# A hybrid decoder block on Trainium2: another order of each engine's work in the four token blocks

## The chip, the cores and the metric

One Trainium2 chip, the same program on 8 cores, each with its own part of the data. A time is device microseconds of the slowest core. In a core, TensorE (PE) multiplies, VectorE (DVE), ScalarE (ACT) and GpSimd (POOL) work elementwise, SyncE (SP) and POOL start most transfers. Each engine runs its own instruction list strictly in order and waits on semaphores of the others.

## The reference

One layer of a decoder trunk, for a prompt (2048 tokens and 16 meta tokens for each core) and 16 sample tokens for each core:

```python
h    = layer_norm(x)                                  # input norm
p    = h @ w_in                                       # x-branch | gate | q | k | v | output gate | low rank
u    = causal_conv4(x_lru); r, i = sigmoid(block_diag(u))
a    = exp(-8 * r * softplus(-lam)); xin = sqrt(1 - a*a) * i * u
hs   = scan(hs * a + xin);  y_lru = hs * gelu(g_lru)
# gated linear attention, 4 heads, chunk by chunk:
o    = masked(q k^T, decay) v + (q exp(b)) S;  S = exp(b_last) S + k^T v
y_gla = rmsnorm(o) * gn_g * silu(g_gla)
h1   = layer_norm(alpha * h + concat(y_lru, y_gla) @ w_out)
y    = layer_norm(alpha * h1 + (silu(h1 @ wg) * (h1 @ wu)) @ wd)
```

The sample tokens do one step of the same recurrences from given states; their attention state (16 x 4 x 64 x 128) is decayed, gets k v added, and is written out.

## The kernel before, in words

The prompt's 2048 tokens are worked in NB = 4 blocks n = 0 to 3 of 512 tokens, each of four tiles of 128 tokens and four attention chunks g = 4n + i. Then comes a long stretch of feed-forward matmuls (up and gate projections, then the down projection), from about 604 us to the end. Before block 0 the first five tiles are normalised and transposed.

Every engine's list is written out by hand: `sync_prog`, `pool_prog`, `pe_prog`, `act_prog` and `dve_prog` hold helper functions and then a loop `for n in range(NB)` which calls them in the order in which the engine runs them. There is no planner. A helper waits with `w.wait_ge(*at(...))` for named marks of other engines and raises its own. PE's results go to PSUM banks; `room(...)` hands out five banks in turn and waits until the bank's last holder has been evicted (the mark `ev`), so the order of calls also decides who waits for whose eviction.

The helpers that matter (p = 4(n-1), "L 0" is the input norm, "L 1" the norm behind the output projection):

- PE: `gates(n,c)` (L833) gate matmuls of channel group c from the cast `ub(n,c)`; `tokmajor` (L796) v and output gate sg; `T(L,t)` (L806) transposes a tile that ACT has cast; `wout(u)` (L823) output projection of tile u of the block before; `score`, `Pm` (L885), `o_mm` (L904 to L924) the attention of a chunk; `yt(g)` (L933) transposes its result; `samp_o` (L943) the sample's read-out; `fgu` (L957) a feed-forward unit of 16 matmuls, which `fill(n, where)` inserts in blocks 2 and 3 only.
- ACT: `cast(L,t)` (L1148), `evT` (L1157), `tanh`, `decay`, `root` (L1291, L1293), `silu(g)` (L1306), `square(g)` (L1316) of a chunk's output, `state(g)` (L1330) writes the state's copy Sb, `gelu`, `fsilu` (L1359), and in block 0 the evictions of vm, vs and ktm (L1428 to L1433).
- DVE: `stats` (L1528) and `fin` (L1560, L1563) of a LayerNorm, `evT` (L1541), `mix` (L1549) adds the output projection to the residual, `conv` (L1619), `qk` (L1634, L1646) evicts q and k, `a2`, `lscan` (L1688), `mask(g)` (L1732), `statev(g)` (L1718, L1723), `osg(g)` (L1746), `rsum(g)` (L1740), `ytev(g)` (L1751), `yl` (L1700).
- POOL: `rstd` (L584, L587), `ub` (L636), `xmul` (L641), `ytk(g)` (L655 to L664) makes the y token tile, `samp_decay(hp)` (L673) multiplies the sample state by its decay, `samp_kv(hp, half)` (L680, L685) adds k v, and `load_at` issues the feed-forward weight loads (L620), each of which waits for the last use of its buffer.
- SP: loads x tiles, spills h to memory and reloads it as the residual, loads and stores the sample state `s_hTf` (L414, L432), all in one written order.

## Time and profile before

| what | value |
|---|---|
| median of 3 runs | 942.65 us (940.81 to 1051.14) |
| profiled execution, its own time | 941.55 us |
| its span, slowest core (5) | 939.7 us; the others 927.1 to 935.6 |
| PE matmul busy | 807.0 us, 86% of the span |
| DVE, ACT, POOL busy | 529.8, 314.1, 272.6 us |
| granted TensorE clock, core 5 | 0.932 on average |
| chain that ended last | PE 67%, DVE 12%, issue 6%, DMA 5%, ACT 5%, POOL 2% |

How to read it: the busy share is an average over stages. PE is nearly solid in the second half and has gaps in the first two blocks, where the chain changes hands between PE, DVE, ACT, POOL and transfers. The granted clock is the share of full speed (2.4 GHz) that PE was given.

### The profile page before, as it was taken

How to read it: one execution, taken by the hardware profiler on the slowest of the kernel's cores; microseconds unless marked ns; L12 is line 12 of the kernel's file. 1: busy time of each engine (PE TensorE's matmuls, PEld its weight loads, DVE VectorE, ACT ScalarE, POOL GpSimd, SP SyncE). 2: the span in 40 equal slices, each digit the busy share in tenths (PEclk: the TensorE clock that was granted, in tenths of full speed). 3: DMA queues.
4: the chain of work that ended last, by engine and by line, in shares of the span. 5: the costliest groups of instructions: out<-in, count | busy, mean ns of one | idle time of the engine just before them, and what ended most of it. 6: DMA issues, size and time to landing. Idle time of an engine off the chain costs nothing.

```text
span 939.7 us, 13170 instructions; the slowest of 8 cores (927.1 to 939.7 us)
## 1 busy us (share of the span) xinstructions
PE 807.0 (86%) x4360; PEld 375.7 (40%) x4360; DVE 529.8 (56%) x776; ACT 314.1 (33%) x525; POOL 272.6 (29%) x347
## 2 busy tenths in 40 slices
PE   0685777986669978999999989999999999999993
PEld 0332332532225433444444444444444444444441
DVE  6586778886694765566465546522122225656564
ACT  1357235462342632563372351221212101111111
POOL 4423543153541232411142221110110004343343
PEclk9998788887878989999999999999999999999997
DMA  7996531323454555470636672499963252232211
GB/s 203 186 209 126 137 119 40 104 77 97 127 134 102 138 115 134 125 143 17 143 90 135 131 163 67 138 201 185 182 110 68 45 179 92 92 113 93 90 66 46
DMA packets 50625, 111.84 MB, mean 119 GB/s; under 512 B 7472, under 2 KB 25600, under 8 KB 50048
## 3 DMA queue, kind: packets, MB, share of 16 engines
q0 software_dynamic: 11744, 40.60, 26.3%
q1 hardware_dynamic: 33488, 65.56, 22.1%
q10 hardware_dynamic: 5328, 4.85, 1.6%
q8 instruction: 36, 0.59, 0.2%
q14 instruction: 29, 0.24, 0.1%
HBM read 119.05 MB, written 32.61 MB: 161 GB/s over the span
## 4 chain that ended last, share of the span: by engine, by line
PE 67%; DVE 12%; issue 6%; DMA 5%; ACT 5%; POOL 2%; SPq 1%; DVEq 0%; ACTq 0%; POOLq 0%
PE ps L957 32%; PE ps L1134 17%; PE ps L823 5%; PE ps L796 5%; PE ps L791 4%; DVE s_U L1619 2%; DMA s_wgu<-wgu 2%; DMA s_hTf<-sg 1%; PE ps L806 1%; DVE s_bst L1528 1%; DMA s_b<-ln_in_b 1%; PE ps L943 1%; ACT s_hb L1148 1%; DVE s_X L1560 1%; DMA h_d<-s_Rr 1%
## 5 line engine op out<-in xcount | busy, mean ns | idle before, releaser
L957 PE MATMUL ps<-s_hT,s_wgu 128*128 128x512 bf16 (+1 forms) x1760 | 328.2, 343 | 17.0 <-DMA s_wgu<-wgu 6.8
L957 PEld LDWEIGHTS ps<-s_hT,s_wgu 128*128 128x128 bf16 x1760 | 147.5, 99 | 188.8 <-issue 32.1
L1134 PE MATMUL ps<-s_wd,s_gT 128*128 128x512 bf16 (+1 forms) x748 | 161.8, 379 | 1.4 <-DVE s_gT L1765 1.4
L1359 ACT ACTIVATE s_stmp<-ps 128x512 f32<-128x512 f32 (+1 forms) x110 | 56.5, 514 | 197.7 <-PE ps L957 141.6
L1765 DVE TENSOR_TENSOR s_gT<-s_stmp,ps 128x512 bf16<-128x512 f32 (+1 forms) x73 | 38.8, 531 | 133.8 <-PE ps L957 124.2
L791 PE MATMUL ps<-s_hT,s_win 128*128 128x512 bf16 (+3 forms) x488 | 105.6, 371 | 4.3 <-DVE s_qbd L1641 1.7
L1134 PEld LDWEIGHTS ps<-s_wd,s_gT 128*128 128x128 bf16 (+1 forms) x748 | 72.6, 97 | 90.2 <-issue 2.4
L620 POOL DMA_DIRECT2D s_wgu<-wgu x52 | 29.4, 565 | 213.2 <-PE ps L957 156.8
L1502 ACT ACTIVATE s_dres<-s_dres,s_rs 128x512 f32<-128x512 f32 (+1 forms) x34 | 25.8, 806 | 141.7 <-POOL s_rs L769 141.7
L823 PE MATMUL ps<-s_wo,s_hT 128*128 128x512 bf16 (+1 forms) x272 | 68.8, 411 | 0.2
L796 PE MATMUL ps<-s_win,s_hT 128*128 128x512 bf16 (+1 forms) x272 | 68.0, 406 | 0.0
L791 PEld LDWEIGHTS ps<-s_hT,s_win 128*128 128x128 bf16 (+1 forms) x488 | 43.2, 101 | 59.4 <-issue 20.7
L1765 DVE TENSOR_TENSOR s_gst<-s_stmp,ps 128x512 bf16<-128x512 f32 x37 | 25.4, 686 | 62.6 <-PE ps L957 46.6
L806 PE MATMUL ps<-s_identb,s_hb 128*128 128x128 bf16 (+2 forms) x272 | 23.1, 234 | 40.7 <-ACT s_hb L1148 40.7
L584 POOL TENSOR_SCALAR s_rs<-s_mv 128x1 f32<-128x1 f32 (+2 forms) x34 | 14.2, 419 | 130.7 <-DVE s_mv L1531 130.6
L1954 DVE TENSOR_TENSOR s_dres<-s_dres,s_g 128x512 f32<-128x512 f32 (+1 forms) x17 | 19.6, 1155 | 55.3 <-ACT s_dres L1502 55.3
L1619 DVE SCALAR_TENSOR_TENSOR s_U<-s_XL,s_pvec,s_U 128x512 f32<-128x512 f32 (+1 forms) x48 | 43.3, 901 | 4.1 <-DVE s_U L1619 0.5
L823 PEld LDWEIGHTS ps<-s_wo,s_hT 128*128 128x128 bf16 (+1 forms) x272 | 28.0, 105 | 36.5 <-issue 11.2
L796 PEld LDWEIGHTS ps<-s_win,s_hT 128*128 128x128 bf16 (+1 forms) x272 | 26.3, 102 | 32.5 <-issue 7.8
L636 POOL CAST s_UB<-s_U 128x512 bf16<-128x512 f32 (+1 forms) x16 | 17.9, 1127 | 73.6 <-DVE s_U L1619 28.1
L806 PEld LDWEIGHTS ps<-s_identb,s_hb 128*128 128x128 bf16 (+2 forms) x272 | 18.8, 106 | 47.8 <-issue 43.6
L1549 DVE SCALAR_TENSOR_TENSOR s_Rr<-s_Rr,ps 128x512 f32<-128x512 f32 (+1 forms) x32 | 21.6, 684 | 24.4 <-PE ps L823 19.9
(164 smaller groups left out, 996.6 us busy)
## 6 DMA issues: line engine op xcount, KB each, us to landing
s_wgu<-wgu POOLq DMA_DIRECT2D x52, 512.0 KB, 7.0
h_d<-s_Rr SPq DMA_DIRECT2D x17, 512.0 KB, 5.5
s_dres<-h_d SPq DMA_DIRECT2D x16, 512.0 KB, 3.8
y_p<-s_dres SPq DMA_DIRECT2D x32, 256.0 KB, 2.2
h_d<-s_X SPq DMA_DIRECT2D x15, 512.0 KB, 2.8
s_Rr<-h_d SPq DMA_DIRECT2D x15, 512.0 KB, 4.3
s_X<-xp SPq DMA_DIRECT2D x14, 512.0 KB, 5.0
s_wd<-wd POOLq DMA_DIRECT2D x11, 512.0 KB, 13.5
```

The source lines that it names most:

```text
L620: e.dma_start(out=wgu[:, x, :, :, :].rearrange("p g k c -> p (g k c)"), in_=wgu_in[f]).then_inc(*land("ld_f%d" % x, "wgu", l))
L791: t = e.matmul(out, lhsT=wt[:, k, m0:m0 + m], rhs=hT[:, k, cols], start=(k == 0), stop=(k == 7))
L796: t = e.matmul(out, lhsT=hT[:, k, c0:c0 + m], rhs=wt[:, k, :], start=(k == 0), stop=(k == 7))
L806: i = e.transpose(out=pb[:, 128 * k:128 * k + P], in_=src[:P, 128 * k:128 * k + 128], identity=identb[:P, :P])
L823: t = e.matmul(ps[0:P, b, :], lhsT=hT[:, k, col:col + P], rhs=wo[:, k, 512 * half:512 * half + 512], start=(k == 0), stop=(k == 7))
L957: m = e.matmul(ps[:, b, 0:N], lhsT=wgu[:, x, g, k, :], rhs=hT[:, k, c0:c0 + N], start=(k == 0), stop=(k == 7))
L1134: t = e.matmul(ps[0:P, b, :], lhsT=gT[:, f, c0:c0 + P], rhs=wd[:, f, 512 * half:512 * half + 512], start=(f == 0), stop=(f == NF - 1))
L1359: e.activation(out=stmp[:, 0:N], in_=ps[:, M.bank("gu", f, t, 0), 0:N], func=AF.Silu).then_inc(*up("act_done", "ev", "gu", f, t, 0))
L1502: e.activation(out=t[:, cs], in_=t[:, cs], func=AF.Identity, scale=rs[:P, x, 0:1], bias=rs[:P, x, 1:2]).then_inc(*up("act_done", "nm2", ix ...
L1549: e.scalar_tensor_tensor(out=s[:P, cs], in0=s[:P, cs], scalar=ALPHA, in1=ps[0:P, M.bank("wo", u, half), :], op0=ALU.mult, op1=ALU.add).the ...
L1619: e.scalar_tensor_tensor(out=Uv, in0=XL[:, x, s0 - 16 + j:s0 - 16 + j + 544 - s0], scalar=CW(c, j), in1=Uv, op0=ALU.mult, op1=ALU.add).the ...
L1765: e.tensor_tensor(out=gst[:, u % 2, :] if inner else gT[:, f, o0:o0 + N], in0=stmp[:, 0:N], in1=ps[:, M.bank("gu", f, t, 1), 0:N], op=ALU. ...
```

## The change

Only the order of calls in the loops over the blocks changes (of four engines); no helper is altered and none is called more or less often. SP's list stays.

```diff
@@ pool_prog, block loop
-            if n == 0:
-                samp_decay(0)
             ytk(4 * n + 1)
...
-            if n == 1:
-                samp_decay(1)
...
             ytk(4 * n + 3)
             load_at(n, "y3")
-            if n == 0:
-                samp_kv(0, 0)
-            if n == 1:
-                samp_kv(1, 0)
+            if nx and n < 2:
+                samp_decay(n)
+                samp_kv(n, 0)
@@ pe_prog
             gates(n, 0)
-            gates(n, 1)
             if n >= 1:
                 wout(p)
+            gates(n, 1)
...
                 if n == 0 and i == 0:
+                    Pm(-1)
                     b = room("sgs")
...
-                if n == 0 and i == 0:
-                    Pm(-1)
                 Pm(4 * n + i)
...
                 if i == 3:
+                    if n >= 1:
+                        wout(p + 3)
                     yt(4 * n + 1)
-                    if nx:
-                        T(0, t_of(n + 1, 2))
             if n >= 1:
-                wout(p + 3)
                 T(1, p + 1)
...
                 if c == 1:
+                    if nx:
+                        T(0, t_of(n + 1, 2))
                     yt(4 * n + 2)
@@ act_prog
             for c in range(4):
                 decay(n, c)
+            if n == 0:
+                (evictions of vm, vs, ktm, from behind the casts)
             root(n, 0)
             root(n, 1)
+            if n == 0:
+                state(0)
...
             for i in range(4):
                 g = 4 * n + i
+                if i >= 1:
+                    square(g - 1)
                 silu(g)
-                if n == 0 and i == 0:
-                    state(0)
...
                 if g < 15:
                     state(g + 1)
-                if i >= 1:
-                    square(g - 1)
...
-                if i == 3:
-                    if nx:
-                        cast(0, t_of(n + 1, 2))
-                        evA(0, t_of(n + 1, 2))
...
             if n >= 1:
                 evA(1, p + 1)
+            if nx:
+                cast(0, t_of(n + 1, 2))
             gelu(n, 1)
             fill(n, "gg1")
             if nx:
+                evA(0, t_of(n + 1, 2))
                 cast(0, t_of(n + 1, 3))
@@ dve_prog
             conv(n, 2)
+            qk(n, 0)
+            conv(n, 3)
+            if n >= 2:
+                evV(1, p - 1)
+            qk(n, 1)
             if nx:
                 stats(0, t_of(n + 1, 0))
-            qk(n, 0)
-            conv(n, 3)
-            qk(n, 1)
-            if n >= 2:
-                evV(1, p - 1)
-            if nx:
-                fin(0, t_of(n + 1, 0))
             fill(n, "k")
             if n >= 1:
                 mix(p)
+            if nx:
+                fin(0, t_of(n + 1, 0))
...
             if n >= 1:
                 mix(p + 1)
+            fill(n, "w1")
+            if n == 0:
+                statev(-1)
+            if n < 2:
+                mask(4 * n)
+                statev(4 * n)
             a2(n, 2)
             a2(n, 3)
-            fill(n, "w1")
+            if n >= 2:
+                fill(n, "a0")
+                mask(4 * n)
+                statev(4 * n)
             lscan(n, 0)
             lscan(n, 1)
...
             for i in range(4):
                 g = 4 * n + i
-                fill(n, "a%d" % i)
-                if g == 0:
-                    statev(-1)
-                mask(g)
-                statev(g)
+                if i >= 1:
+                    fill(n, "a%d" % i)
+                    mask(g)
+                    statev(g)
                 if i == 0:
                     lscan(n, 2)
                     lscan(n, 3)
-                    if n >= 1:
-                        fin(1, p + 1)
                 else:
                     osg(g - 1)
                     rsum(g - 1)
+                if i == 1 and n >= 1:
+                    fin(1, p + 1)
...
                 if i == 3:
-                    ytev(g - 2)
                     if nx:
                         stats(0, t_of(n + 1, 3))
-                        evV(0, t_of(n + 1, 2))
                     if n >= 1:
                         mix(p + 3)
+                    ytev(g - 2)
             osg(4 * n + 3)
             rsum(4 * n + 3)
+            if nx:
+                fin(0, t_of(n + 1, 3))
             yl(n, 0)
...
-            if nx:
-                fin(0, t_of(n + 1, 3))
...
             fill(n, "gg1")
+            if nx:
+                evV(0, t_of(n + 1, 2))
             ytev(4 * n + 2)
```

## Rows read from the trace of the kernel before

**Rows 1.** Busy time by stretch, core 5. Stretch and length, busy PE, weight loads, DVE, ACT, POOL, clock, DMA.

```profile
34.50:81.90 47.40, 42.05 (x244) 18.77 (x244) 35.76 (x81) 23.58 (x62) 7.11 (x8) 0.93 1.02 193
81.90:94.00 12.10, 1.65 (x41) 1.36 (x40) 6.72 (x10) 10.93 (x17) 6.89 (x6) 0.61 0.33 82
94.00:135.00 41.00, 30.36 (x190) 14.14 (x186) 27.76 (x43) 13.48 (x26) 20.86 (x21) 0.74 0.45 117
135.00:165.00 30.00, 21.74 (x81) 8.41 (x82) 26.54 (x34) 13.64 (x31) 11.08 (x10) 0.86 0.24 71
165.00:193.00 28.00, 27.81 (x140) 13.60 (x138) 22.15 (x31) 14.20 (x20) 6.54 (x8) 0.85 0.37 113
193.00:225.00 32.00, 19.10 (x113) 9.85 (x114) 27.84 (x40) 14.25 (x24) 15.93 (x18) 0.73 0.18 50
225.00:249.50 24.50, 15.21 (x82) 6.93 (x80) 14.85 (x19) 7.08 (x9) 11.66 (x13) 0.85 0.66 171
249.50:412.00 162.50, 140.80 (x703) 64.88 (x702) 103.55 (x144) 70.73 (x111) 48.60 (x64) 0.90 0.55 123
412.00:604.00 192.00, 184.66 (x948) 85.58 (x948) 114.39 (x163) 80.66 (x120) 44.38 (x57) 0.99 0.46 108
```

**Rows 2.** Waits of PE, 34 to 604 us: total, times, longest.

```profile
PE ps L933 <- POOL s_ytok L664: 15.7, 4, 6.6
PE ps L806 <- ACT s_hb L1148: 12.1, 5, 3.6
```

**Rows 3.** Order of time, ACT and DVE: start, duration, instruction, [idle before <-releaser].

```profile
86.39 0.57 ACT L1428 ACTIVATE s_pk<-ps 16x512 bf16<-16x512 f32 x1
...
93.18 0.47 DVE L1718 COPY s_Stmp<-ps 128x128 f32<-128x128 f32 x2
...
100.15 0.69 DVE L1732 TENSOR_TENSOR s_scm<-ps,s_tri 128x512 bf16<-128x512 f32 x1 [1.58 <-PE ps L904]
```

**Rows 4.** Order of time: the sample decay on POOL, and DVE and PE near it.

```profile
108.65 4.73 POOL L673 TENSOR_TENSOR s_hTf<-s_hTf,s_ess 128x1024 f32<-128x1024 f32 x2 [1.23 <-DMA s_hTf<-sg]
...
111.73 2.73 DVE L1563 SCALAR_TENSOR_TENSOR s_X<-s_X,s_rs,s_b 128x1024 f32<-128x1024 f32 x1
...
130.75 1.28 DVE L1563 SCALAR_TENSOR_TENSOR s_X<-s_X,s_rs,s_b 128x1024 f32<-128x1024 f32 x1
...
240.29 4.25 POOL L673 TENSOR_TENSOR s_hTf<-s_hTf,s_ess 128x1024 f32<-128x1024 f32 x2 [10.08 <-DMA s_hTf<-sg]
...
248.94 0.59 PE L933 MATMUL ps<-s_identb,s_ytok 128*128 128x128 bf16 x4 [6.56 <-POOL s_ytok L664]
```

**Rows 5.** The chain that ended last: start, us, what; transfers ahead of the second decay.

```profile
225.81 7.37 DMA h_d<-s_Rr
...
234.26 5.90 DMA s_hTf<-sg
```

**Rows 6.** Order of time, DVE and PE in block 1.

```profile
157.35 1.28 DVE L1528 BATCH_NORM_STATS2 s_bst<-s_X 128x6 f32<-128x512 f32 x2
...
164.18 0.59 PE L833 MATMUL ps<-s_UB,s_gw 128*128 128x512 bf16 x1 [3.19 <-DVE s_qT L1634]
...
196.65 0.27 PE L904 MATMUL ps<-s_qT,s_kT 64*128 64x128 bf16 x2 [3.76 <-DVE s_scm L1732]
...
219.83 0.59 PE L933 MATMUL ps<-s_identb,s_ytok 128*128 128x128 bf16 x4 [3.54 <-POOL s_ytok L664]
...
224.03 1.01 PE L806 MATMUL ps<-s_identb,s_hb 128*128 128x128 bf16 x8 [3.62 <-ACT s_hb L1148]
```

**Rows 7.** Order of time, DVE: three convolution steps beside kv, and three later.

```profile
151.61 5.82 DVE L1619 SCALAR_TENSOR_TENSOR s_U<-s_XL,s_pvec,s_U 128x512 f32<-128x512 f32 x3
...
160.82 2.62 DVE L1619 SCALAR_TENSOR_TENSOR s_U<-s_XL,s_pvec,s_U 128x512 f32<-128x512 f32 x3
```

**Rows 8.** Order of time, PE in block 2.

```profile
274.14 1.18 PE L833 MATMUL ps<-s_UB,s_gw 128*128 128x512 bf16 x2 [4.77 <-DVE s_qT L1634]
...
341.39 4.92 PE L957 MATMUL ps<-s_hT,s_wgu 128*128 128x512 bf16 x16 [4.96 <-ACT s_osq L1316]
```

More of the change, by code:

```diff
@@ L1412, in act_prog @@
                 decay(n, c)
+            if n == 0:
+                w.wait_ge(*at("mm", "vm"))
+                e.activation(out=vm, in_=ps[0:16, M.bank("vm"), :], func=AF.Copy).then_inc(*up("act_done", "ev", "vm"))
+                w.wait_ge(*at("mm", "vs"))
+                e.activation(out=vs, in_=ps[64:80, M.bank("vs"), :], func=AF.Copy).then_inc(*up("act_done", "ev", "vs"))
+                M.same(("vs",), ("ev", "vs"))
+                w.wait_ge(*at("mm", "ktm"))
+                e.activation(out=ktm, in_=ps[0:16, M.bank("ktm"), :].bitcast(BF16)[:, 0:256], func=AF.Copy).then_inc(
+                    *up("act_done", "ev", "ktm"))
             root(n, 0)
             root(n, 1)
+            if n == 0:
+                state(0)
             if n == 2:
@@ L1425, in act_prog @@
                 cast(1, p)
-            if n == 0:
-                w.wait_ge(*at("mm", "vm"))
-                e.activation(out=vm, in_=ps[0:16, M.bank("vm"), :], func=AF.Copy).then_inc(*up("act_done", "ev", "vm"))
-                w.wait_ge(*at("mm", "vs"))
-                e.activation(out=vs, in_=ps[64:80, M.bank("vs"), :], func=AF.Copy).then_inc(*up("act_done", "ev", "vs"))
-                M.same(("vs",), ("ev", "vs"))
-                w.wait_ge(*at("mm", "ktm"))
-                e.activation(out=ktm, in_=ps[0:16, M.bank("ktm"), :].bitcast(BF16)[:, 0:256], func=AF.Copy).then_inc(
-                    *up("act_done", "ev", "ktm"))
             fill(n, "w1")
```

## The prediction

> **What bounds the kernel now.** I first read the busy time by stretch, cut at the kernel's own blocks [rows 1]. PE holds the kernel: from 412 us on it is busy for 184.66 of 192.00 us, and nothing that the change touches can win much there. The first two blocks are another matter. Block 0 (34.5 to 135 us) has PE busy 42.05 + 1.65 + 30.36 = 74.1 of 100.5 us, block 1 (135 to 249.5 us) 21.74 + 27.81 + 19.10 + 15.21 = 83.9 of 114.5 us, and some of that busy time runs at the lower of PE's two clocks (a granted clock of 0.61 to 0.86 in the sparse stretches is a mixture of 1.2 and 2.4 GHz). Together PE idles 57 us there, in block 2 another 21.7 us.
>
> Then the waits of PE [rows 2]: they are many and short, and none is one engine's throughput. PE waits for y tokens of POOL, for casts of ACT, for the q eviction of DVE, for the state copy. DVE is the second bound: in block 1 it is busy 26.54 + 22.15 + 27.84 + 14.85 = 91.4 of 114.5 us [rows 1]. So block 1 can't fall by more than about 23 us by reordering, and block 0 (DVE 35.76 + 6.72 + 27.76 = 70.2, PE 74.1 of 100.5) by no more than about 26.
>
> Last I read the engines in order of time around the largest waits [rows 3 to 8].
>
> **The change part by part.** No instruction is added or dropped, so each part costs what it makes wait and brings the wait that it ends.
>
> *Block 0, the first chunk.* ACT evicts vm, vs and ktm only at 86.39 us, behind two roots and a cast; PE needs those banks for sgs and Pm(-1), and DVE copies the first state at 93.18 us [rows 3]. In this 12.1 us PE works for 1.65 us [rows 1]. New: the evictions follow decay(0,3), Pm(-1) stands ahead of sgs, and the state copy, mask(0) and statev(0) come right after a2(0,1). PE is then ready some 11 us sooner. But mask(1) still follows the four scans on DVE, and these follow root, xmul and a2, which this change leaves in their order. Followed, scan 3 ends near 92.5 us, so mask(1) starts there and not at 100.15 us [rows 3]: 7.6 us, of which 1.5 us is the stats pair that no longer stands ahead of qk (its like in block 1 takes 1.28 us and an aggregate [rows 6]).
>
> *Block 0, the chunk loop.* Samp_decay(0) stands ahead of ytk(1) on POOL: 4.73 us, with 1.23 us of waiting for its load, and the LayerNorm instruction of DVE beside it takes 2.73 us, where its like in a quieter stretch takes 1.28 [rows 4]. The y tokens hold silu(3), and the square that osg waits for was queued behind that silu and behind the state. New: square stands ahead of silu, decay is behind all four ytk. In 94 to 135 us DVE is busy 27.76 of 41.0 us [rows 1], so 13.2 us is idle. My walk closes 10 of them; I take 8, since latencies between engines stay, and give back 1.5 for the decay that now runs beside yl and the next block's convolution. Sum of block 0: 7.6 + 8 - 1.5 = 14 us (bounds: 6, if only the first part holds, and 18, if the walk holds whole).
>
> *Block 1.* (a) Stats behind qk: both q evictions 1.5 us sooner; PE waited for each; the second wait, 3.19 us, is shown [rows 6]. (b) wout(p) between the gates: its first half needs only the bank of k(0), so it fills that 3.19 us; its second half and gates(1) then wait for k(1). Gates(1) come some 2 us after their old place relative to the q eviction, hidden by the two halves of mix on DVE. (c) mask(4) ahead of a2(2) and the scans ends PE's wait of 3.76 us at 196.65 [rows 6]. a2(2) is 1.2 us later, which root(2) shows, but DVE has its work meanwhile. (d) wout(p+3) ahead of yt, and the transpose of the next block later: PE's waits for y tokens and for casts, 3.54 and 3.62 us [rows 6], parts of the totals in [rows 2]. (e) decay(1) waits 10.08 us for its load and holds ytk(7) behind it; PE waits 6.56 us at 248.94 [rows 4]. With the decay last, ytk(7) runs as soon as its sum is there. The PE waits named are 3.2 + 3.8 + 3.5 + 3.6 + 6.6 = 20.7 us, with the first q eviction nearly 24; DVE's bound is 23. I take 17 + 1 for the clock: PE's transposes and projections in 193 to 225 us run at a granted clock of 0.73 [rows 1], less 1 for DVE beside decay and kv: 17 us (bounds 8 and 23).
>
> *POOL's queue at the edge of blocks 1 and 2.* Decay(1) and kv(1,0) now stand together ahead of the wgu loads and of ub(2,0) and ub(2,1), which gates(2) need. The load of S(1,1) hangs on a chain of SP: h_d spill 7.37 us, load_r, the load itself 5.90 us, landed at 240.2 [rows 5]. All of it hangs on fin(0,11) of DVE. In my walk S lands about 5 us after ytk(7) would allow decay to start, and decay plus kv (4.25 us [rows 4], and kv, two instructions over the same size, estimated alike) end some 4 us ahead of need: gates(2,0) run 24.6 us after the block's start (274.14 [rows 8] less 249.5). Cost 0; each us beyond that margin is lost whole.
>
> *Block 2.* Gates and wout win about 1 us. `fill(w1)` now stands ahead of a2(2) and a2(3), so DVE waits for a silu of ACT first: about 1.4 us on root(2), the scans and hlast, behind which POOL issues the wgu load that PE waits 4.96 us for [rows 8] (the row names osq; the load landed last). Square ahead of silu puts the fill's silu behind o_mm: up to 0.8 us. Stats ahead of ytev give back 0.7. Sum 0 (bounds -4 and +3).
>
> *Block 3.* evV ahead of qk(1) releases T's bank 1.3 us sooner; the rest is covered by PE's dense work (184.66 of 192.00 us). Sum +1 (0 and 3). From 604 us on: 0.
>
> **Sum.** 14 + 17 + 0 + 1 = 32 us. The profiled execution took 941.55 us (span 939.7 on the slowest core); its time less 32 is 909.5, and as the median of the runs is 942.65, 1.1 above, I say 910 us.
>
> **Rivals.**
> 1. *The port and DVE as bound.* Decay and kv run beside DVE's convolution, the work that paces each block's head: three steps took 5.82 us beside kv and 2.62 without much beside them [rows 7], 3.2 us for two POOL instructions. If all moved decay time (4.73 + 4.25) is laid on DVE's path, and 6 us of the latencies that I closed stay, the gain is 32 - 9 - 6 = 17 to 20 us: about 923. For: [rows 4, 7]. Against: the same instructions already blocked DVE where they stood. The Trainium skill ("SBUF — State Buffer", Who interferes with whom) says that a DVE instruction with two SBUF inputs and a GpSimd instruction that reads SBUF exclude each other for their whole length; the trace agrees in direction (2.73 us), and the mask, which reads PSUM and one tile, stayed at 0.69 us.
> 2. *The gain goes into block 2's wgu waits.* Two buffers, loads issued in POOL's order behind ytk. If the order of w1 and square costs its bound, and the edge of block 2 stalls for 5 us, 32 - 9 = 23: about 919.
> 3. *No change (within 2%).* SP's chain of spills and loads, in order, sets the blocks' pace: if S(1,1) lands where it did (240.2), decay and kv end at 249 and ub(2,1) at 252; block 2 could then start only some 10 us sooner and block 0's gain is absorbed. Gain 5 to 15: about 932. Against: its links start with fin of DVE, which moves with the rest.
> 4. *Slower.* The same stall made worse: S(1,1) or the rows of vbx land so late that POOL, with ub, rstd, xmul and the wgu loads queued behind, stops. Each us is one us; it decides only from about 4 + 32 us of lateness, and slower by 2% needs 19 more. Nothing in [rows 5] is near that: about 962.
>
> **How the numbers follow.** As forecast (gain 27 to 44): 0.56; rivals 1 and 2 (gain 19 to 27): 0.26; rival 3: 0.15; slower: 0.03. Two per cent of 942.65 is 18.9 us, about what a measurement of this kernel tells from no change. Faster by over that: 0.56 + 0.26 less 0.02 for the edge = 0.80; within: 0.17; slower: 0.03. The range for 8 in 10 goes down to 897, where both blocks give the whole of their bounds (18 + 23 + 3 + 3 = 47 would be 896), and up to 926, past rivals 1 and 2; rival 3 and slower are mostly left out.
>
> **What would show it.** Right: block 1's projections start near 119 to 121 us and block 2's near 217 to 222; the wait for s_Stmp and that for s_pk are gone, the wait for s_ytok falls from 15.7 to under 5 us; POOL's decay waits for its load after all four ytk; the stretch after 412 (old) keeps its length. PE's clock in block 1 rises above 0.82. Wrong: DVE rows of L1619 near 1.9 us each beside L673 with PE waiting for ub (rival 1); longer waits for s_wgu (rival 2); PE waiting for s_UB behind POOL's decay at the edge of block 2 (rivals 3 and 4).

## The result, and the profile after

The changed kernel takes 926.93 us (median of 4 runs, 926.52 to 929.83) where the kernel before takes 942.66: a ratio of 0.9846, 95% interval 0.9817 to 0.9875, so 1.5% faster. The forecast was 910 us with a range up to 926. The direction was right; the gain is 15.7 us where 32 were forecast, a little under half, and the time lies 0.9 us outside the range.

The profiled execution took 926.52 us; its span is 924.6 us on the slowest core, 7 (939.7 us before, core 5). The first view is the busy time by stretch of core 7, cut at the blocks (columns as in [rows 1]):

```profile
34.00:81.00 47.00, 39.81 (x239) 18.12 (x240) 34.80 (x80) 24.46 (x68) 6.80 (x9) 0.93 1.04 187
81.00:88.00 7.00, 6.26 (x70) 3.31 (x68) 3.89 (x9) 5.71 (x8) 2.67 (x2) 1.00 0.62 129
88.00:129.50 41.50, 29.57 (x180) 13.23 (x180) 35.09 (x55) 19.46 (x35) 28.15 (x26) 0.79 0.57 163
129.50:143.50 14.00, 13.98 (x45) 5.39 (x46) 10.69 (x12) 7.73 (x18) 4.60 (x4) 0.76 0.21 56
143.50:180.00 36.50, 31.15 (x142) 16.57 (x140) 30.23 (x40) 14.88 (x22) 8.86 (x10) 0.81 0.27 79
180.00:233.00 53.00, 40.36 (x230) 18.45 (x227) 45.06 (x66) 24.95 (x38) 28.37 (x30) 0.90 0.34 94
233.00:291.00 58.00, 46.58 (x219) 21.79 (x219) 44.06 (x52) 22.27 (x42) 25.05 (x21) 0.88 0.56 127
291.00:397.00 106.00, 90.22 (x469) 41.19 (x467) 60.91 (x91) 48.88 (x69) 33.78 (x46) 0.94 0.62 130
397.00:589.00 192.00, 186.03 (x948) 86.19 (x948) 112.52 (x162) 80.55 (x119) 44.91 (x56) 0.98 0.46 107
```

The dead stretch of block 0, 1.65 us of PE in 12.1 us [rows 1], is gone (PE is busy for 6.26 of 7.00 us there). Block 1 is shorter, but its head, 129.5 to 180 us, has PE at a granted clock of 0.76 and 0.81, and block 2 (233 to 397 us) now takes 164 us. The waits of PE from 34 to 604 us, core 7 (total, times, longest; the view of [rows 2]):

```profile
PE ps L952 <- DMA s_wgu<-wgu: 12.3, 3, 5.9
PE ps L801 <- ACT s_hb L1143: 5.7, 4, 2.4
PE ps L818 <- DVE s_hT L1535: 5.4, 1, 5.4
PE ps L899 <- DVE s_scm L1726: 4.7, 1, 4.7
PE ps L828 <- DVE s_qT L1628: 4.3, 2, 2.2
PE ps L838 <- DVE s_pk L1582: 3.8, 2, 2.8
PE ps L828 <- ACT s_vtok L1294: 2.6, 1, 2.6
```

(The lines moved by five on PE and ACT and by six on DVE: L801 is the old L806, L1613 the old L1619, L1694 the old L1700.) The waits for y tokens, 15.7 us before [rows 2], have left the list's head, and those for casts halved (12.1 to 5.7). The wait for v tokens is new. The one for s_pk, the input of the z projection, has grown: at the edge of blocks 0 and 1 it is 2.78 us on every core, where three cores of the kernel before waited 1.4 us and the others 0 to 0.3. The one for hT stands in block 2, ahead of the output projection; before, the gates there waited 4.4 us for the same copy.

Since all experiments below differ in where a block's time goes, one table holds them. A block's length runs from the start of its z matmul to that of the next block's, in the profiled execution, as median over the 8 cores (z of block 0 starts near 40 us in all). "Sum" is blocks 0 to 2; from block 3's z to the end every kernel takes 526 to 528 us. Time and ratio are those of the timed runs; each ratio is against runs of the kernel before on the same chip.

| kernel | block 0 | block 1 | block 2 | sum | median us | ratio (95%) |
|---|---|---|---|---|---|---|
| before | 98.5 | 112.7 | 154.6 | 365.8 | 942.66 | |
| changed | 86.8 | 103.0 | 163.5 | 353.3 | 926.93 | 0.985 (0.982 to 0.988) |
| e1 blocks 2, 3 in old order | 87.3 | 103.4 | 159.9 | 350.6 | 926.27 | 0.984 (0.981 to 0.988) |
| e2 sample decay at old place | 92.2 | 116.1 | 155.9 | 364.2 | 938.74 | 0.999 (0.996 to 1.002) |
| e3 before, sample move alone | 96.3 | 108.0 | 158.7 | 363.0 | 936.46 | 0.996 (0.994 to 0.998) |
| e4 second sample half later | 86.8 | 102.5 | 162.0 | 351.3 | 931.25 | 0.989 (0.985 to 0.994) |
| e5 state loaded early | 88.0 | 103.5 | 158.6 | 350.1 | 921.44 | 0.980 (0.978 to 0.982) |
| e6 block 2's end in old order | 87.1 | 103.0 | 160.1 | 350.2 | 927.73 | 0.987 (0.985 to 0.990) |
| e7 = e5 + e6 | 87.2 | 103.5 | 155.5 | 346.2 | 922.07 | 0.980 (0.978 to 0.983) |
| e8 changed, second half's work cut | 87.6 | 102.5 | 153.6 | 343.7 | 918.83 | 0.978 (0.976 to 0.980) |
| e9 changed, both halves' work cut | 84.0 | 95.6 | 153.5 | 333.1 | 910.83 | 0.970 (0.966 to 0.975) |
| e10 before, both halves' work cut | 95.4 | 105.4 | 152.0 | 352.8 | 926.51 | 0.987 (0.985 to 0.988) |
| e11 = e5, decay ahead of two ytk | 86.7 | 103.0 | 157.5 | 347.2 | 923.07 | 0.982 (0.981 to 0.984) |
| e12 block 1's head in old order | 86.7 | 103.5 | 163.6 | 353.8 | 930.16 | 0.991 (0.989 to 0.993) |
| e13 = e5, v copy ahead of cast | 86.3 | 103.5 | 157.0 | 346.8 | 923.71 | 0.982 (0.979 to 0.984) |
| e14 = e5, z later in block 1 | 87.3 | 101.2 | 157.8 | 346.3 | 922.82 | 0.980 (0.976 to 0.983) |
| e15 = e13 + e14 | 86.6 | 100.3 | 157.6 | 344.5 | 919.10 | 0.977 (0.975 to 0.980) |
| e16 = e15 + e6 | 87.0 | 100.9 | 154.9 | 342.8 | 918.37 | 0.976 (0.973 to 0.980) |

(In the profiled executions of e1, e2, e4 and e9 two cores of one die ran at a granted clock of 0.918 to 0.930: e9's blocks are medians of the other six cores, and by such medians e4's block 2 would be 160.6 and e2's blocks 91.3, 116.3 and 155.6, while of e9's four timed runs the two without such cores took 906.74 and 907.67 us.)

So blocks 0 and 1 gave 11.7 and 9.7 us, block 2 took 8.9 back, and the rest did nothing. Blocks 1 and 2 fall into a head, from z to the first P matmul (the state's product with the first chunk's v), and a tail, from there to the next z. Medians of the same cores, in us:

| kernel | head 1 | tail 1 | head 2 | tail 2 |
|---|---|---|---|---|
| before | 49.2 | 63.5 | 68.1 | 86.5 |
| changed | 52.0 | 50.8 | 71.7 | 91.7 |
| e1 | 52.3 | 50.8 | 72.9 | 87.0 |
| e3 | 49.1 | 58.9 | 70.9 | 87.8 |
| e5 | 51.7 | 51.9 | 67.1 | 91.5 |
| e6 | 51.8 | 51.2 | 71.9 | 88.2 |
| e8 | 51.9 | 50.8 | 62.0 | 92.0 |
| e9 | 45.0 | 50.6 | 62.0 | 91.4 |
| e10 | 46.1 | 59.3 | 64.9 | 87.0 |
| e12 | 51.7 | 51.7 | 71.8 | 91.8 |

### The profile page after: what moved, and what is told of

Read it like the earlier page. It is cut to its first block, busy times and chain, and to the rows that moved or that the text cites. A ratio compares the mean times of both kernels' runs of the same rounds, so it can differ in the third digit from the quotient of the medians.

```text
span 924.6 us, 13171 instructions; the slowest of 8 cores (914.1 to 924.6 us)
## 1 busy us (share of the span) xinstructions
PE 807.6 (87%) x4360; PEld 376.3 (41%) x4360; DVE 527.4 (57%) x776; ACT 314.0 (34%) x525; POOL 282.6 (31%) x347
## 4 chain that ended last, share of the span: by engine, by line
PE 67%; DVE 12%; DMA 6%; issue 6%; ACT 5%; POOL 2%; DVEq 0%; ACTq 0%; SPq 0%; POOLq 0%
PE ps L952 31%; PE ps L1129 18%; PE ps L786 5%; PE ps L791 5%; PE ps L818 4%; DMA s_win<-w_in 3%; DVE s_U L1613 2%; DMA s_wgu<-wgu 2%; DVE s_bst L1522 1%; PE ps L938 1%; PE ps L801 1%; DMA s_b<-ln_in_b 1%; DVE s_X L1554 1%; DVE s_Rr L1554 1%; DMA h_d<-s_Rr 1%
## 5 line engine op out<-in xcount | busy, mean ns | idle before, releaser
L952 PE MATMUL ps<-s_hT,s_wgu 128*128 128x512 bf16 (+1 forms) x1760 | 327.7, 343 | 18.0 <-DMA s_wgu<-wgu 12.3
L786 PE MATMUL ps<-s_hT,s_win 128*128 128x512 bf16 (+3 forms) x488 | 108.5, 378 | 11.6 <-DMA s_win<-w_in 3.7
L818 PE MATMUL ps<-s_wo,s_hT 128*128 128x512 bf16 (+1 forms) x272 | 65.9, 398 | 6.0 <-DVE s_hT L1535 5.4
L801 PE MATMUL ps<-s_identb,s_hb 128*128 128x128 bf16 (+2 forms) x272 | 22.2, 229 | 35.9 <-ACT s_hb L1143 34.3
L1613 DVE SCALAR_TENSOR_TENSOR s_U<-s_XL,s_pvec,s_U 128x512 f32<-128x512 f32 (+1 forms) x48 | 44.8, 934 | 3.8
L758 POOL TENSOR_SCALAR s_rs<-s_mv 128x1 f32<-128x1 f32 (+1 forms) x17 | 3.8, 221 | 107.6 <-DVE s_mv L1952 107.6
L641 POOL TENSOR_TENSOR s_U<-s_U,s_S 128x512 f32<-128x512 f32 (+1 forms) x16 | 23.4, 1466 | 42.1 <-ACT s_S L1288 35.5
L801 PEld LDWEIGHTS ps<-s_identb,s_hb 128*128 128x128 bf16 (+2 forms) x272 | 18.1, 104 | 43.1 <-issue 39.5
## 6 DMA issues: line engine op xcount, KB each, us to landing
s_wd<-wd POOLq DMA_DIRECT2D x11, 512.0 KB, 14.3
```

The source lines that it names most:

```text
L641: e.tensor_tensor(out=U[:, c, lo(n):544], in0=U[:, c, lo(n):544], in1=S[:, c % 2, lo(n):544], op=ALU.mult).then_inc(*up("pool_done", "X", ...
L786: t = e.matmul(out, lhsT=wt[:, k, m0:m0 + m], rhs=hT[:, k, cols], start=(k == 0), stop=(k == 7))
L801: i = e.transpose(out=pb[:, 128 * k:128 * k + P], in_=src[:P, 128 * k:128 * k + 128], identity=identb[:P, :P])
L818: t = e.matmul(ps[0:P, b, :], lhsT=hT[:, k, col:col + P], rhs=wo[:, k, 512 * half:512 * half + 512], start=(k == 0), stop=(k == 7))
L952: m = e.matmul(ps[:, b, 0:N], lhsT=wgu[:, x, g, k, :], rhs=hT[:, k, c0:c0 + N], start=(k == 0), stop=(k == 7))
L1613: e.scalar_tensor_tensor(out=Uv, in0=XL[:, x, s0 - 16 + j:s0 - 16 + j + 544 - s0], scalar=CW(c, j), in1=Uv, op0=ALU.mult, op1=ALU.add).the ...
```

## The experiments

**First question: why is block 2 longer?** Two theories. A: the sample work (decay and products, about 9 us of POOL for each half) now stands beside DVE's convolutions at a block's head, and DVE is held. B: the new order inside blocks 2 and 3, where feed-forward fills are mixed in, is itself worse.

*e1*: `if n in (0, 1)` around every new order of PE, ACT and DVE, the old order for n = 2 and 3; the sample move stays.

> The changed kernel with the orders of before in blocks 2 and 3 (all engines); the new orders in blocks 0 and 1 and the late sample decay of both halves stay. Block 2, from its z matmul to that of block 3, took 154.6 us before and 163.5 changed. Theory A (the late sample decay and its products, now beside VectorE's convolutions of block 2, cost the 8.9 us): block 2 stays at 160 to 164, total 924 to 928. Theory B (the new order inside blocks 2 and 3, which was made for blocks 0 and 1 and here runs among the feed-forward fills, costs it): block 2 back at 154 to 156, total 917 to 920. If both have a share, block 2 near 158 to 159, the head (z to the first v) still 3 to 4 us late and the tail back.

Block 2 fell by 3.6 us, with its head no sooner (first P matmul 72.9 us after z, 71.7 in the changed kernel) and its end sooner; block 3 and what follows lost 1.0, and the time didn't move. So B holds the tail of block 2: 91.7 us against 86.5 before, and 87.0 with the old order. It does not hold the head, which grew by 3.6 us.

*e2*: the reverse, POOL's sample decay and products back at their old places in the changed kernel; *e3*: only that move, on the kernel before.

```diff
@@ e3 on before, pool_prog (e2 undoes the same in the changed kernel)
-            if n == 0: samp_decay(0)      # ahead of ytk(4n+1)
-            if n == 1: samp_decay(1)      # ahead of ytk(4n+3)
...
+            if n < 2:                     # behind ytk(4n+3)
+                samp_decay(n)
+                samp_kv(n, 0)
```

> The changed kernel with the sample decay of both halves at its old place on GpSimd's queue. Theory A: block 2 falls to 155 to 159, and blocks 0 and 1 give back what the decay's move gave them (one decay of 4.7 us in block 0, so 2 to 5 us); total 921 to 926. Theory B: block 2 stays at 162 to 164; total 929 to 932 by what blocks 0 and 1 give back.

> The kernel before with the sample decay's move alone. Theory A: block 2 grows from 154.6 to 160 or more, blocks 0 and 1 gain 2 to 5 us; total 943 to 947. Theory B: block 2 stays at 154 to 156; total 937 to 941.

Both say A for block 2: with the decay at its old place it takes 155.9 us instead of 163.5, and on the kernel before the move alone lengthens it from 154.6 to 158.7, between what the two theories expected. The totals missed in both, 938.74 us where 921 to 932 stood and 936.46 where A said 943 to 947. The miss of e2 is the larger finding: without the sample move the whole change is worth nothing (ratio 0.999), since block 1 is 116.1 us, 3.4 longer than before. POOL and PE in e2, core 5, in order of time:

```profile
234.53 3.75 POOL L673 TENSOR_TENSOR s_hTf<-s_hTf,s_ess 128x1024 f32<-128x1024 f32 x2 [17.30 <-DMA s_hTf<-sg]
```

```profile
242.11 0.59 PE L933 MATMUL ps<-s_identb,s_ytok 128*128 128x128 bf16 x4 [11.86 <-POOL s_ytok L664]
```

The load of the second state lands where SP's list lets it. When the other parts bring block 1's end forward, POOL only waits longer for it, 17.30 us instead of 10.08 [rows 4, the same core], ytk(7) stands behind, and PE waits 11.86 us instead of 6.56 [rows 4]. So the parts are not additive: the sample move is worth 2.8 us alone (365.8 to 363.0) and 10.9 us on top of the rest (364.2 to 353.3).

*e4*: the second half's decay and first products behind `ub(2,1)`, its last behind `ub(2,3)`.

> The changed kernel with the second sample half's decay and products put later still, behind the sums of the second and of the fourth group in block 2, so that they don't run beside the convolutions. Theory A: the convolutions beside them are back at about 2.5 us for each (4.4 us for three of them now), the head of block 2 is 3 us sooner; total 922 to 924. Theory B: block 2 within 1 us of 163.5, total 926 to 928.

No gain in time. The twelve convolution steps of block 2's head (lines of DVE from 4 us ahead of block 2's z to 62 us behind it, core 7; busy, mean ns), in order: e4, the changed kernel, e5, the kernel before, and e8, which leaves the second half's sample work out:

```profile
L1618 DVE SCALAR_TENSOR_TENSOR s_U<-s_XL,s_pvec,s_U 128x512 f32<-128x512 f32 x12 | 14.6, 1219 | 1.2
```

```profile
L1613 DVE SCALAR_TENSOR_TENSOR s_U<-s_XL,s_pvec,s_U 128x512 f32<-128x512 f32 x12 | 14.3, 1189 | 1.2
```

```profile
L1613 DVE SCALAR_TENSOR_TENSOR s_U<-s_XL,s_pvec,s_U 128x512 f32<-128x512 f32 x12 | 12.4, 1031 | 1.2
```

```profile
L1619 DVE SCALAR_TENSOR_TENSOR s_U<-s_XL,s_pvec,s_U 128x512 f32<-128x512 f32 x12 | 12.5, 1043 | 1.6 <-DVE s_U L1619 0.5
```

```profile
L1615 DVE SCALAR_TENSOR_TENSOR s_U<-s_XL,s_pvec,s_U 128x512 f32<-128x512 f32 x12 | 9.2, 764 | 1.3
```

Block 2 is 1.5 us shorter in the median, the time is not: later is no better. The work only meets other convolution steps (14.6 us against 14.3), and then a normalization. The expected 2.5 us for each group did not come.

**Second question: is it the place beside the convolutions?** First the collision itself, changed kernel, core 7, order of time at the start of block 2, POOL and then DVE:

```profile
233.65 4.68 POOL L673 TENSOR_TENSOR s_hTf<-s_hTf,s_ess 128x1024 f32<-128x1024 f32 x2 [10.43 <-DMA s_hTf<-sg]
238.29 2.08 POOL L680 TENSOR_TENSOR s_vbx<-s_vbx,s_ks 128x1024 f32<-128x1024 f32 x1
240.51 2.62 POOL L685 TENSOR_TENSOR s_hTf<-s_hTf,s_vbx 128x1024 f32<-128x1024 f32 x1
```

```profile
236.48 2.13 DVE L1605 TENSOR_SCALAR s_U<-s_XL,s_pvec 128x512 f32<-128x512 f32 x1
238.71 5.81 DVE L1613 SCALAR_TENSOR_TENSOR s_U<-s_XL,s_pvec,s_U 128x512 f32<-128x512 f32 x3
...
246.45 2.46 DVE L1613 SCALAR_TENSOR_TENSOR s_U<-s_XL,s_pvec,s_U 128x512 f32<-128x512 f32 x3
```

Three steps take 2.46 us alone and 5.81 beside POOL. POOL was ready at 223.2 and waited 10.43 us for the load; this wait put the work beside the convolutions. *e5* takes the wait away and *e6* asks for B's part at the block's end alone; *e7* does both, and *e8* cuts the second half's work to one of 128 columns.

```diff
@@ e5, sync_prog
         load_vb(1, 0)
+        load_S(1, 0)
+        load_S(1, 1)
         spill_h(11)
         load_x(13)
-        load_S(1, 0)
         spill_h1(1)
         load_r(4)
-        load_S(1, 1)
@@ e8, samp_decay and samp_kv, for hp == 1
-  in0=Sx(half)
+  in0=Sx(half)[:, :, 0:1]
```

> The changed kernel with one edit on SyncE's queue: the four loads of the second sample half's state are issued ahead of the 11th spill, some 35 us sooner (they were issued at 218.6 and 226.3 us of the changed kernel and held the decay on GpSimd from 223.2 to 233.65). Theory A: the decay and its first products run at 223 to 233 us, beside VectorE's copies out of PSUM, so the first convolutions of block 2 are back near 0.65 and 1.03 us each (2.1 and 1.5 to 2.2 in the changed kernel); block 2 falls from 163.5 to 158 to 161, total 921 to 924. Theory B: block 2 stays at 162 to 164, total 926 to 928.

> The changed kernel with the order at a block's end (third and fourth group: output projection, transposes, normalization of the next block's tiles) as before in block 2 alone; the rest stays. Theory B in its narrow form (it is this part of the order that costs 3.6 us between the first and the second transposed group of block 2, 20.0 us against 16.4 before, and 2.6 us in the wait for the copy of the next block's third tile at 377.5): block 2 at 160 to 161, total 922 to 924. Theory A alone: block 2 at 163 to 164, total 926 to 928. If it is another part of the order that costs (the scores' fills, the squares), the same.

> Both of the two edits together. If A and B are separate costs and add up: block 2 at 154 to 158, total 917 to 921. If one hides behind the other: no better than the better of the two.

> The changed kernel with the second sample half's decay and products on GpSimd cut to one of 128 columns (the sample state of those heads isn't computed; all waits and transfers stay). This takes away all that this work can do to VectorE. Theory A: all convolutions of block 2 are back at 0.65 and 1.03 us, the first gates of block 2 come 3 to 4 us after its z matmul sooner, its first scores 5 to 7 us sooner (71.7 now); block 2 at 156 to 159, total 919 to 922. Theory B, and the rival that the head of block 2 is late since it starts sooner than its transfers: block 2 at 162 to 164, total 925 to 928.

e5 did what A asked, and the time followed: 921.44 us. POOL and DVE in e5, core 7:

```profile
217.46 4.20 POOL L673 TENSOR_TENSOR s_hTf<-s_hTf,s_ess 128x1024 f32<-128x1024 f32 x2
...
242.36 2.63 POOL L685 TENSOR_TENSOR s_hTf<-s_hTf,s_vbx 128x1024 f32<-128x1024 f32 x1
```

```profile
231.80 2.46 DVE L1613 SCALAR_TENSOR_TENSOR s_U<-s_XL,s_pvec,s_U 128x512 f32<-128x512 f32 x3
...
240.57 5.83 DVE L1613 SCALAR_TENSOR_TENSOR s_U<-s_XL,s_pvec,s_U 128x512 f32<-128x512 f32 x3
```

The decay runs ahead of the block and the first convolution is clean; the last products still hit a later group (5.83 us). The twelve steps are back at what the kernel before had (12.4 against 12.5 us), and so is block 2's head, 67.1 us against 68.1. e8, without the second half's work, brings block 2 to 153.6 us, 9.9 less, though it too waits for the load:

```profile
227.64 0.97 POOL L674 TENSOR_TENSOR s_hTf<-s_hTf,s_ess 128x8 f32<-128x8 f32 x2 [11.03 <-DMA s_hTf<-sg]
```

```profile
229.10 2.46 DVE L1615 SCALAR_TENSOR_TENSOR s_U<-s_XL,s_pvec,s_U 128x512 f32<-128x512 f32 x3
```

So the rival that the head of block 2 is late because its transfers are is out, and A is shown for the head: 62.0 us without the work, 71.7 with it. The tail stays at 92.0 us, so it is not A's. e6 confirms B for 3.4 us of block 2, all of them in the tail (91.7 to 88.2): the old order has no wait like this of the changed kernel, for a copy that the change moved behind a fill:

```profile
377.53 1.67 PE L952 MATMUL ps<-s_hT,s_wgu 128*128 128x512 bf16 x7 [2.58 <-DVE s_hT L1535]
```

Yet its time stayed at 927.73 us: in the profiled executions the median core ended 1.4 us sooner (917.8 against 919.2) and the slowest 0.7. e7 against e5 repeats it: 3.1 us less in block 2, the same time. What moves the median core by 3 us need not move the slowest: in e7 the slowest core, 3, has a block 2 of 161.7 us where the median is 155.5. I did not find why that core kept it.

*e11* put the decay of the second half ahead of ytk(6), into 5 us in which POOL idled.

> The changed kernel with the early load of the second half's state (921.4 us) and, on top, the decay of that half between the second and the third group's tokens of block 1, where GpSimd idled 5 us (207.9 to 213.0 us), ahead of the last two. Theory A: the products move forward by the decay's 4.5 us, and less of them stands beside the convolutions; total 918 to 921. If the decay there holds the third group's tokens: 922 to 925.

923.07 us at 0.982: no gain over e5 (0.980). Block 2 lost another 1.1 us, the slowest core nothing.

**Third question: is the rest of the shortfall the sample work too?** e9 and e10 cut both halves' work in both kernels, which leaves the order alone.

> The changed kernel with the decay and products of both sample halves on GpSimd cut to one of 128 columns (the sample state isn't computed). Beside the run with only the second half cut (918.8 us, block 0 87.6, block 1 102.5, block 2 153.6), it shows what the first half costs at the edge of blocks 0 and 1. Theory A (the sample work is paid for where it stands beside VectorE's instructions with two SBUF inputs): block 0 and 1 together 4 to 8 us shorter, total 911 to 915. If the first half is hidden (it runs from 121.9 to 131 us, largely beside PSUM readers): 917 to 919.

> The kernel before with the same cut of both halves. Its difference to the changed kernel with the cut is what the order alone is worth, without the sample work. Theory A alone (the order brings its 32 us and the sample work takes half of it back): 24 to 32 us between the two, so this kernel at 937 to 941. If the forecast of the order was itself too high (block 1's waits of TensorE were not all on the path): 10 to 18 us between the two, this kernel at 926 to 931.

Here A as the only cause falls. Without sample work the order is worth 352.8 - 333.1 = 19.7 us in blocks 0 to 2 (ratio 0.970 against 0.987, about 15 us in the timed medians, 19 by e9's two shorter runs), not 32. The sample work costs 13.0 us in the kernel before (3.1, 7.3 and 2.6 in blocks 0, 1 and 2) and 20.2 us in the changed one (2.8, 7.4 and 10.0): the difference of 7.2 is block 2's 7.4, less 0.3 in block 0. So of the 32 us, 12.3 don't come from the order when the sample work is gone, and 7.4 were paid in block 2 for where that work stands.

Two sums hide opposites. In block 2 the order alone, e10 to e9, shortens the head by 2.9 us (64.9 to 62.0) and lengthens the tail by 4.4 (87.0 to 91.4). In block 1 the equal costs of 7.3 and 7.4 us are not the same cost: in the kernel before 4.2 of them lie in the tail (63.5 against 59.3), where ytk(7) stood behind the decay, and 3.1 in the head; in the changed kernel 0.2 lie in the tail and 7.0 in the head (52.0 against 45.0). So the moved decay did free ytk(7), and block 1's head gave it back.

**Fourth question: where did block 1's share go?** Its first P matmul comes 52.0 us behind z, where it came 49.2 before, although two waits for q are shorter. *e12* gives back the old order of that head alone (statistics ahead of qk, both gates ahead of the output projection).

> The changed kernel with the order of the head of block 1 alone as before: statistics of the next tile ahead of the q evictions, normalization right behind the k evictions, output projection behind both gates. The prediction gave this part 3 to 4 us of block 1 (the second q wait of 3.19 us and 1.5 us sooner evictions). If so: block 1 from 103.0 to 106 to 107, total 929 to 931. If the head is paced by VectorE and by TensorE's clock, so that only the place of the wait changed: block 1 at 102 to 104, total 926 to 928.

P at 51.7 us: the head's order is worth nothing to block 1 (103.5 against 103.0). The 930.16 us lie higher than the 926.93 of the changed kernel; block 3 and what follows took 528.1 us against 526.2, and what ties that to block 1's head stays open.

PE's rows show what the head holds. Changed kernel, core 7, edge of blocks 0 and 1, POOL, DVE and PE:

```profile
121.87 4.20 POOL L673 TENSOR_TENSOR s_hTf<-s_hTf,s_ess 128x1024 f32<-128x1024 f32 x2
...
128.51 2.35 POOL L685 TENSOR_TENSOR s_hTf<-s_hTf,s_vbx 128x1024 f32<-128x1024 f32 x1
```

```profile
120.92 0.68 DVE L1535 COPY s_hT<-ps 128x1024 bf16<-128x1024 bf16 x1
121.52 0.68 DVE L1745 TENSOR_TENSOR s_hT<-ps,s_pvec 128x512 bf16<-128x512 bf16 x1
122.12 4.50 DVE L1694 TENSOR_TENSOR s_hT<-s_A,s_hT 128x512 bf16<-128x512 f32 x2
126.54 0.68 DVE L1745 TENSOR_TENSOR s_hT<-ps,s_pvec 128x512 bf16<-128x512 bf16 x1
127.14 1.52 DVE L1906 TENSOR_TENSOR s_hT<-s_osm,s_smg 128x16 bf16<-128x16 f32 x4
128.69 0.68 DVE L1582 COPY s_pk<-ps 16x512 f32<-16x512 f32 x1
```

```profile
123.02 3.72 PE L786 MATMUL ps<-s_hT,s_win 128*16 128x512 bf16 x16
129.52 3.42 PE L838 MATMUL ps<-s_pk 16*128 16x512 f32 x4 [2.78 <-DVE s_pk L1582]
132.87 14.13 PE L786 MATMUL ps<-s_hT,s_win 128*128 128x512 bf16 x56
...
162.66 0.38 PE L828 MATMUL ps<-s_UB,s_gw 128*128 128x512 bf16 x1 [2.59 <-ACT s_vtok L1294]
162.87 5.86 PE L938 MATMUL ps<-s_qbd,s_hTf 128*128 128x2 f32 x32
```

The two yl beside the decay take 4.50 us, and 0.68 each in e9; the PSUM readers around them keep their 0.68. So s_pk is late, PE waits 2.78 us, and then it runs slower: z and the 56 projections take 17.3 us, 14.0 in the kernel before. In e9 (DVE and PE, core 7), with no such wait, the 14 us from z on have a granted clock of 1.00, and so they have in the kernel before (a new row, core 7):

```profile
120.02 0.68 DVE L1694 TENSOR_TENSOR s_hT<-s_A,s_hT 128x512 bf16<-128x512 f32 x1
```

```profile
124.57 1.98 PE L838 MATMUL ps<-s_pk 16*128 16x512 f32 x4
```

```profile
138.80:152.80 14.00, 14.00 (x61) 6.14 (x61) 11.91 (x13) 8.49 (x21) 6.38 (x4) 1.00 0.28 77
```

Slow yl were there before too, beside the kv that stood at this edge. The kernel before, core 7, DVE and PE:

```profile
132.34 4.54 DVE L1700 TENSOR_TENSOR s_hT<-s_A,s_hT 128x512 bf16<-128x512 f32 x2
...
137.40 0.42 DVE L1903 TENSOR_TENSOR s_hT<-s_osm,s_smg 128x16 bf16<-128x16 f32 x4
```

```profile
133.54 5.36 PE L791 MATMUL ps<-s_hT,s_win 128*16 128x512 bf16 x16 [0.24 <-ACT s_hT L1157]
```

The wait has two other parts: DVE's four small steps grew from 0.42 to 1.52 us, and PE's 16 matmuls ahead of z, once 5.36 us at a granted clock of 0.67, now take 3.72 at full clock, so that PE arrives 1.6 us sooner and waits. That the clock then costs time on the path is shown by cores where it fell less. In e5 (core 7), e6 (core 5) and e8 (core 7) PE waits the same 2.78 us, but z runs at full speed and the 14 us have 0.88:

```profile
128.77 1.95 PE L838 MATMUL ps<-s_pk 16*128 16x512 f32 x4 [2.78 <-DVE s_pk L1582]
```

There the head of block 1 takes 47.9 to 48.0 us where the other cores of the same kernels have 51.7 or more: the deeper fall, with what follows from it, costs 3.8 us. The shallower one cost nothing in the kernel before: on cores 0, 2 and 5 PE waited 1.4 us and had 0.88, and their heads of 48.5 to 50.2 us are like the others', whose clock was 1.00 (48.9 to 49.6).

Later PE waits 2.59 us for v tokens: ACT copies them behind the cast of the next tile, which now waits for a fin moved behind mix; and the sample products behind that wait take 5.86 us, where the kernel before has

```profile
173.21 3.70 PE L943 MATMUL ps<-s_qbd,s_hTf 128*128 128x2 f32 x32
```

The clock has a hand in these too: the 6 us from 162.7 have 0.61. In e12 this wait is gone and the products take 3.71 us, but PE waits 3.66 and 3.19 us for q instead of 2.14 and 0.40, and the head is as long as before. So these two are the price of the new head's order, and its shorter waits for q paid for them. *e13* removes the wait for v tokens, *e14* fills the one for s_pk with another projection, *e15* does both, *e16* adds e6. All stand on e5.

```diff
@@ e13, act_prog
+            vev(4 * n)
             if nx:
                 cast(0, t_of(n + 1, 0))
-            vev(4 * n)
@@ e14, pe_prog
-                if c == 0:
+                if c == (1 if n == 1 else 0):
                     zproj(n, 0)
```

> The version with the early load of the second half's state (921.4 us) and, on ScalarE, the copy of each block's first v tokens ahead of the cast of the next block's tile. If the wait for that copy and what follows it hold block 1's head: the wait of 2.67 us for v tokens is gone, the sample products run at about 3.7 us instead of 6.8, the stretch from the first v projection to the transposes of k falls from 19.5 to 14 to 17 us, block 1 from 103.5 to 98 to 101, total 916 to 919. If VectorE paces that stretch anyway: block 1 at 102.5 to 104, total 921 to 922.

> The version with the early load (921.4 us) and, in block 1, the z projection one convolution input later (behind the second projection of x), so that TensorE has 3.6 us of work while VectorE copies its input. If the clock's fall behind that wait costs the 3.3 us: the first 14 us of block 1 run at a granted clock near 1.00 (0.53 to 0.76 now in their first half), the first gates come 14 to 15 us after the block's start instead of 17.1, total 918 to 920. If only the wait's place changes: total 921 to 922.

> Both. If they are two costs on one path they add up: block 1 at 95 to 99, total 913 to 917; if one hides the other, as the better of the two.

> Both, and the old order at the end of block 2 (which took 3 to 4 us from block 2 in two pairs of runs, without a gain in the slowest core). Expected 0 to 3 us below the version without it, 911 to 916.

e13 fails: the wait on ACT is gone and its place is taken by one for DVE's copy of the second v tile, with the products as slow as before, 6.40 us (core 7):

```profile
162.57 6.40 PE L938 MATMUL ps<-s_qbd,s_hTf 128*128 128x2 f32 x32 [1.72 <-DVE s_vtok L1700]
```

Block 1 stays at 103.5 us. e14 partly holds: the wait shrinks to 1.16 us, the first 14 us behind z have a granted clock of 0.88 instead of 0.76 in e13 (which keeps the wait), and block 1 falls by 2.3 (z itself stands one projection later, so the sum, 346.3 us against 350.1, says it better):

```profile
127.00:141.00 14.00, 13.94 (x52) 5.81 (x53) 13.17 (x13) 7.62 (x18) 7.89 (x5) 0.88 0.38 114
```

Its time alone (922.82 us, 0.980) is e5's within the interval. Both together are worth 3.2 us in block 1 and give 919.10 us, 0.977; with e6's order 918.37 us, 0.976. These are the best two versions here that do the whole work; their intervals don't tell them apart: 2.3 to 2.4% under the kernel before, and 0.8 points under the changed one.

## Why the prediction was half right

The forecast gain of 32 us came out as 12.5 in blocks 0 to 2. Three steps failed: the head of block 1, counted as a gain and 2.8 us longer; the edge of blocks 1 and 2, priced at 0, which cost 7.4 us; and the tail of block 2, where the new order costs 4.4 us and stood at about 0.

- **Block 0, forecast 14 us (6 to 18), measured 11.7.** The mechanism is as written: the first P matmul comes 11.2 us sooner after z. Mask(1) followed less: it comes 53.2 us after z where it came 58.1 (medians), so 4.9 of the forecast 7.6 us, and PE waits 4.7 us for it on core 7. From there to the block's end 6.8 us came, where 8 - 1.5 was forecast. The 1.5 for the decay beside yl was a cost already there: the sample's share of block 0 is 3.1 us before (e10) and 2.8 now (e9).
- **Block 1, forecast 17 us (8 to 23), measured 9.7.** This is one failed step. Its tail held: from the first P matmul to the block's end 63.5 us became 50.8. The order, waits (c) and (d) with 10.9 us named, gave 8.7 of it (e10 to e9, 59.3 to 50.6), and the freed ytk(7) of (e) the other 4.0 (4.6 in e3). Its 6.6 us was the slowest core's wait; the median core waited 4.7. Its head failed. (a) and (b) counted PE's waits for q, 3.2 us and more, as gain, and the head is 2.8 us longer. The order alone is worth 1.1 us there (46.1 to 45.0), and nothing in the changed kernel (e12), since a wait for v tokens, 2.6 us, and slower sample products, 2.2, took the place of the waits for q; the fin moved behind mix was never followed to ACT's queue. The clock had no term for this place: "I take 17 + 1 for the clock" held for the block as a whole, 0.82 to 0.85 (medians over the cores), but in the 52 us of the head it fell from 0.87 to 0.81, and the deep fall behind the s_pk wait costs 3.8 us.
- **Edge of blocks 1 and 2, forecast 0.** The second failed step: "Cost 0; each us beyond that margin is lost whole". The queue was right (decay waited 10.43 us for its load behind all four ytk, and ub(2,0) then waited 0.38 us for DVE). But only POOL's queue was asked, not what DVE does meanwhile. e8 measures 9.9 us for the work there; e10 says that 2.6 of such cost were there before, so the step that stood at 0 cost about 7.4.
- **Block 2, forecast 0 (-4 to +3).** The order itself costs 1.5 us (152.0 to 153.5, e10 to e9), inside its bounds, but by luck: the head gained 2.9 us where "about 1" was forecast, and the tail lost 4.4. Of this loss e6 finds 3.4 us in the new order at the block's end, whose output projection, transpose and copies have no term in the forecast of block 2.
- **Block 3 and the rest, forecast 1 and 0.** 526.2 us before and after, so the 1 did not come.
- **Rival 1** (port and DVE as bound, 923 us) had the mechanism of block 2's head and nearly the size. Its sign, convolution steps "near 1.9 us each", is what the rows show (5.81 us for three), beside the products rather than the decay. Block 1's head, block 2's tail and block 0's mask(1) are not in it, so the nearness of its number is in part luck. By size alone the 15.7 us fall below the 18.9 that the prediction divided its chances at, on the side with 0.17. Rival 1 shared a chance of 0.26 with rival 2, on the argument that "the same instructions already blocked DVE where they stood". They did, and were beside less of DVE's path there. The Trainium skill ("SBUF — State Buffer", Who interferes with whom) says that a DVE instruction with two SBUF inputs excludes a GpSimd one that reads SBUF, and one with at most one such input outside the two-port modes doesn't; the rows agree: 2.25 us for a yl of 0.68, unchanged 0.68 for the PSUM readers. (The prediction's own witness for the second half, the mask of 0.69 us at 100.15 [rows 3], is none: the decay ran from 108.65 on [rows 4].)
- **Rivals 2 and 3.** The wgu waits took little more: 6.1 us in the median core, where it was 4.9 (12.3 on core 7, 5.6 there before). Rival 3's premise, S(1,1) landing late by SP's chain, was right in part: e5, which moves that load, is worth 4 us by the ratios and 5.5 by the medians.

## What to carry to other kernels

When a step moves behind another, ask twice what it will run beside: once for its own queue, and once for the engine that it slows, here VectorE. A wait of the bound engine is a gain only if the next wait isn't already standing behind it; follow the block to its next checkpoint before adding waits up, and take the waits from a middle core, not only from the slowest (6.56 against 4.67 us for the wait of (e)). A sum that comes out can hide two opposites: cut the block at a mark inside it. And where a step waits for a transfer, move the transfer first (e5: two loads, no computing touched, 4 to 5.5 us).

## What the runs showed of the hardware

- Beside 9.4 us of GpSimd work on 128x1024 f32 tiles DVE lost about 3.3 us on three convolution steps (5.81 against 2.46), 1.5 us on a single-input f32 step (2.13 against 0.53 to 0.77), and nothing on copies out of PSUM. So a single-input step from SBUF to SBUF is hit too.
- After a 2.78 us wait PE's granted clock was 0.53 over the first 7 us of block 1 (changed kernel, core 7), nearly the lower of its two levels (1.2 of 2.4 GHz), where it is 1.00 without the wait (e9). PE had been busy for 4.9 of 5 us and then, with the wait, for 2.2 of the last 5. z and the projections took 3.3 us longer, more than the wait itself.
- The same wait behind the same 4.9 and 2.2 us of busy time did not always cost so much: on core 7 of e5 the first 14 us had 0.88 instead of 0.76. After waits of 1.4 us (before, cores 0, 2 and 5) they had 0.88 too.
